# Hybrid DeltaNet and attention layer: triangular inverse from 32x32 blocks on GpSimd, one half-level on TensorE, T by transposition

### What is the reference?

```python
m = jnp.where(strict, jnp.einsum("bhncd,bhnsd->bhncs", k_beta, k) * decay, 0.0)
eye = jnp.eye(CHUNK, dtype=jnp.float32)                      # CHUNK = 64
t_inv = lax.linalg.triangular_solve(eye + m, jnp.broadcast_to(eye, m.shape), left_side=True, lower=True)
u = jnp.einsum("bhncs,bhnsd->bhncd", t_inv, v_beta)
w = jnp.einsum("bhncs,bhnsd->bhncd", t_inv, k_beta * jnp.exp(g_cum)[..., None])
...
def step(state, xs):                                         # over the chunks, in order
    v_new = u_i - jnp.einsum("bhcd,bhde->bhce", w_i, state)
    ...
```

### Which lines change?

The diagonal blocks are now 32x32. Each takes four partitions, and each of these holds every fourth row of U, with a whole copy of the block of A. The substitution has 31 steps instead of 15, in four parts with other GpSimd steps between them, and yields U alone. `expand` lays out U alone, a new VectorE step `turn` transposes 32x32 blocks to get T, and the one level left before the last makes U alone, followed by one more transposition for T's lower block. The transfers follow the new layouts. AQ shares the buffer of E2, small tiles are put into `sm`, and the lists of all five engines are ordered anew.

```diff
-BB = 16
+BB = 32
 NB = P // BB
-LEVELS = 3
+LEVELS = 2
...
+SPLIT = 4
+SUB_PARTS = 4
 GH = NG // HALVES
-HB = P // HALVES
+HB = GH * GC * NB
...
@@ sync: gdump, gread, tput, tget
-                    sp.dma_start(a_scr[g], A[:, GC * g:GC * (g + 1), :].rearrange("p c n -> p (c n)"))\
-                        .then_inc(a_out[g], 16)
+                    for b in range(NB):
+                        rows = slice(BB * b, BB * (b + 1))
+                        dst = bass.AP(a_scr.tensor, a_scr.offset + (g * GC * NB + b) * BB * BB,
+                                      [[BB, BB], [NB * BB * BB, GC], [1, BB]])
+                        sp.dma_start(dst, A[rows, GC * g:GC * (g + 1), rows]).then_inc(a_out[g], 16)
...
+                    for s in range(SPLIT):
+                        dst = A32[first + s:first + GC * NB * SPLIT:SPLIT, :, :].rearrange("q i j -> q (i j)")
+                        sp.dma_start(dst, src).then_inc(a32_in[g // GH], 16)
...
+                    for s in range(SPLIT):
+                        dst = bass.AP(t_scr.tensor, t_scr.offset + (half * HB * BB + s) * BB,
+                                      [[BB * BB, HB], [SPLIT * BB, BB // SPLIT], [1, BB]])
+                        sp.dma_start(dst, U32[s:P:SPLIT, :, :]).then_inc(u_out[half], 16)
...
@@ tensor: z2
+                    pe.wait_ge(turned_t, LEVELS * gi + v + 1)
...
-                            for r in HALF[0:LEVELS - 1 - v]:
-                                pe.matmul(Z[r, c * 32:(c + 1) * 32], Ys[r, c, :], blocks(T_[r, c, :], BB << v, 0),
-                                          start=True, stop=True)
                             for r in HALF:
-                                mm = pe.matmul(Z[r, (GC + c) * 32:(GC + c + 1) * 32], T_[r, c, :],
+                                mm = pe.matmul(Z[r, c * 32:(c + 1) * 32], T_[r, c, :],
                                                blocks(Ys[r, c, :], BB << v, 1), start=True, stop=True)
...
@@ vector
+                elif kind == "turn":
+                    h, g = a
+                    gi = NG * h + g
+                    dve.wait_ge(expanded, gi + 1)
+                    dve.transpose(TU[:, g % 2, 0, :, :].rearrange("p c n -> p (c n)"),
+                                  TU[:, g % 2, 1, :, :].rearrange("p c n -> p (c n)")).then_inc(turned_t, 1)
...
-                        dve.copy_predicated(changed(g % 2, b), level[:, v, :, :].rearrange("p s (q n) -> p s q n", n=b),
-                                            ZB[0][:, 0:2 * GC * 32].rearrange("p (s q n) -> p s q n", s=2, n=b))\
-                            .then_inc(tu, 1)
+                        dve.copy_predicated(changed(g % 2, b), level[:, v, :].rearrange("p (q n) -> p q n", n=b),
+                                            ZB[0][:, 0:GC * 32].rearrange("p (q n) -> p q n", n=b)).then_inc(tu, 1)
...
+                            dve.transpose(T_[32:64, :, 0:32], U_[0:32, :, 32:64]).then_inc(turned_t, 1)
...
@@ gpsimd: sub
-                    for k in range(BB - 1):
-                        below, known = slice(k + 1, BB), slice(0, k + 1)
-                        shape = [HB, BB - 1 - k, k + 1]
+                    for k in range(part * BB // SUB_PARTS, min((part + 1) * BB // SUB_PARTS, BB - 1)):
+                        below, known = slice(k + 1, BB), slice(0, k // SPLIT + 1)
+                        shape = [P, k // SPLIT + 1, BB - 1 - k]
...
-                        pool.tensor_tensor(prod16[on, below, known], A16[on, below, k:k + 1].to_broadcast(shape),
-                                           T16[on, k:k + 1, known].to_broadcast(shape), ALU.mult).then_inc(sub_step, 1)
+                        pool.tensor_tensor(prod32[:, known, below], A32[:, None, below, k].to_broadcast(shape),
+                                           U32[:, known, k:k + 1].to_broadcast(shape), ALU.mult).then_inc(sub_step, 1)
...
-                        pool.tensor_tensor(T16[on, below, known], T16[on, below, known], prod16[on, below, known], ALU.add)\
+                        pool.tensor_tensor(U32[:, known, below], U32[:, known, below], prod32[:, known, below], ALU.add)\
                             .then_inc(sub_step, 1)
...
@@ gpsimd: expand
-                    for side in range(2):
...
-                        op = pool.tensor_tensor(TU[:, g % 2, side, :, :].rearrange("p c (b j) -> p c b j", b=64 // BB),
-                                                rows, mask, ALU.mult)
-                    op.then_inc(expanded, 1)
+                    pool.tensor_tensor(TU[:, g % 2, 1, :, :].rearrange("p c (b j) -> p c b j", b=64 // BB), rows, mask,
+                                       ALU.mult).then_inc(expanded, 1)
```

More of the change, by code:

```diff
@@ L167 @@
[L167 to L171, removed]
@@ L182 @@
[L182 to L185, removed]
+        xb conv xb ba xb dv conv xb dv conv dv conv xb*2 ba*3 dv conv xb ba conv*4 xb*2 ba*2 conv*3 dv xb*2 ba*2
@@ new lines @@
+        dv*4 xb ba xb ba dv*3 xb ba xb dv ba xb ba*2 dv ba dv*6 conv*2 gate conv gate conv*5 dv*7 gram dv kq*4 gram
+        tv kq*4 conv*36 tv gram conv*4 kq*8 conv*3 tv gram conv kq*6 tv kq*10 y kq*2 z2 kq*2 z0*2 sc y z0 sc tk z2
+        z0 y sc*2 s2 z2 s3 z1*4 s1 conv*2 s2 conv*6 y gq oq z2 s3 conv*3 s1 conv pt*2 s2 conv*3 s3 pt*2 conv s1 conv
+        tk pv s2 gram s3 sc conv*6 sc conv s1 y conv*2 s2 z2 conv s3 tv y sc s1 conv*5 sc z2 kq*2 tk gram s2 kq*2
+        conv*6 s3 conv*2 s1 conv*3 s2 pt conv*5 s3 conv*3 gram s1 conv*6 s2 conv tv conv*3 s3 conv*2 s1 conv kq s2
@@ new lines @@
+        kq*4 s3 kq*4 s1 kq*2 s2 kq*2 s3 kq*2 s1 kq*2 s2 y kq*4 s3 z2 kq s1 kq*2 s2 kq*2 tv kq*6 conv*2 y s3 pt*2 s1
+        z2 conv y conv s2 tk z2 gram s3 pt z1*3 s1 z1 y pv z2 s2 sc s3 sc z0*3 s1 sc s2 z0 s3 dv s1 dv s2 dv tv s2
+        dv*2 y s3 tk z2 sc dv y dv*2 conv*7 s3 z2 tk s1 conv dv*7 s2 dv*4 gram dv*13 conv*5 s3 pt conv s1 conv*2 s2
+        conv*6 s3 conv*3 s1 conv*2 s2 conv tv y s3 conv*3 gram conv*2 s1 conv*2 s2 conv s3 conv*2 s1 conv*2 s2
+        conv*3 s3 pt*2 s1 conv*3 s2 pt conv*2 z1*2 pv z1*2 sc s3 z2 sc conv*2 s1 sc conv s2 sc tv conv*2 y conv*3 kq
@@ new lines @@
+        tk kq*3 conv*8 kq*2 pt kq*3 z2 pt*2 gram gq s3 kq*3 pt s1 kq*2 s2 kq s3 kq*5 s1 oq pv kq y kq*2 s2 kq s3 kq
+        z2 s1 kq*2 s2 kq s3 y kq*4 s1 tk kq s2 kq tv gram kq*2 s3 conv*2 s1 conv*2 z0*4 conv*4 sc conv*3 sc conv z2
+        sc y s2 sc z2 s3 dv*3 s1 dv y s2 dv*11 pt s3 pt z2 s1 dv*2 s2 dv s3 tk dv s1 dv*3 s2 dv s2 tv dv conv y
+        conv*2 gram z2 oq conv*5 y dv pt z2 tk s3 dv*3 s3 pt dv s1 dv*2 s2 dv conv s3 conv*2 s1 conv*2 s2 conv*2 s3
+        conv*2 s1 conv*2 s2 conv s3 tv y gq s1 z2 gram s2 pv s3 y sc s1 tk z2 conv sc conv s2 sc s3 conv*2 z1 s1
@@ new lines @@
+        z1*3 conv*4 s2 sc s3 conv*4 s1 kq*2 s2 kq s3 tv kq s1 conv*2 s2 conv s3 conv y conv*2 s1 gram z2 conv*5 s2 y
+        s3 conv tk z2 conv s1 conv*2 s2 conv*3 s3 conv*2 s1 conv*2 s2 conv*2 s3 kq gram s1 tv kq*3 s2 kq s3 y kq s1
+        z2 kq s2 kq y kq s3 z2 pt s1 pt kq*3 s2 pt*2 s3 kq tk kq s1 pv kq s2 kq tv kq s2 s3 kq s3 kq s1 sc kq s2 kq
+        s3 kq*2 s1 kq y kq z2 kq s2 y kq s3 z2 tk s1 sc kq s2 sc s3 kq*3 s1 kq dv*2 s2 sc dv s3 dv*2 s1 dv*2 s2 dv*3
+        s3 dv*3 s1 y dv z2 s2 pt y s3 pt dv pt s1 z2 pt s2 dv s3 dv y dv*2 s1 tk dv*2 s2 dv*4 s3 z2 dv*7 conv y s1
@@ L201 @@
-        wo dv wo s2 wo y dv wo s2 conv wo pv convb s2 ot z0 full ot y s2 tk ex*2 s2 ot prg*4 s2 oq ot pt s1 pt s2 pt
-        s3 s1 pt ot s2 s3 pv ot
+        xq w xq xb xq w xb xq w xb xq w xb xq*3 conv xb*2 xq*2 dv xq convb xb xq xb*2 xq conv xq xb*2 xq convb xq
+        xb*2 dv xb*3 gate*2 dv gate*4 conv convb gbm*2 e2 dv gbm tv gbm kq conv convb conv convb conv convb conv w
+        tv convb conv w convb kq tv conv convb tv kq w y kq full kq w y tk z0 y s2 w ex z1 ex full prg*3 w conv y s2
@@ new lines @@
+        oq prg convb pt*2 s2 w pt*2 conv tk gbm pv s2 convb w gbm conv y s2 full tv y convb conv gbm ex*2 tk convb
+        kq s2 prg*4 conv s2 pt convb conv convb conv w s2 tv conv w convb s2 kq convb s2 kq s2 y full kq s2 tv kq y
+        pt*2 y conv s2 tk gbm pt full w y z1 pv s2 w gbm s1 s2 z0 s3 s1 s2 w convb tv y s2 tk s3 full w ex*2 y dv
+        prg*4 tk conv w s2 convb dv e2 dv gbm dv w pt conv s2 convb conv s2 tv convb y conv s2 convb conv s2 pt*2
+        convb s2 pt conv convb pv z1 full s2 tv ex y conv w tk ex kq prg*4 conv w pt gbm pt*2 kq pt w s2 convb kq oq
@@ new lines @@
+        w y pv s2 convb full s2 kq y tk s2 gbm tv kq w conv z0 w conv y s2 w ex full ex s2 y prg*3 dv prg pt*2 s1 dv
+        s2 tk s3 s1 convb s2 tv convb dv y gbm oq full conv y pt tk convb s2 s3 pt gbm s2 e2 w dv s2 conv s2 convb y
+        tv full s2 pv y tk s2 gbm conv z1 convb s2 ex conv s2 ex kq tv s2 convb prg*3 y prg conv full s2 y tk convb
+        s2 conv w gbm convb s2 conv tv w s2 y convb s2 full kq y w pt s1 pt s2 pt*2 w tk s3 s1 pv s2 kq tv s2 s3 s2
+        e2 kq y full s2 y tk s2 kq s2 ex*2 s2 dv prg*4 y s2 pt y full pt*3 s2 wo*2 y dv tk wo s2 wo dv full wo*2 dv
@@ L203 @@
```

(150 more changed lines are left out.)

102 lines of the change are left out of this document (24 added, 78 removed).

### What does the profiler show before the change?

The page is one execution under the profiler, slowest core; times in us unless marked ns, Lnnn a source line. Parts: engine busy times, 40 slices in busy tenths (PEclk is TensorE's granted clock), DMA queues, the critical chain, the costliest instruction groups (busy, mean ns, idle before and its releaser), DMA issues.

```text
span 696.8 us, 17753 instructions; the slowest of 8 cores (687.6 to 696.8 us)
## 1 busy us (share of the span) xinstructions
PE 666.9 (96%) x6873; PEld 477.5 (69%) x6873; DVE 458.2 (66%) x1140; ACT 329.5 (47%) x775; POOL 218.9 (31%) x473
## 2 busy tenths in 40 slices
PE   5989999999999998999999999999999999999893
PEld 3957944655676667867856677767796776898461
DVE  4899564889576634878366656787625766377754
ACT  5685343356447443583145433764214654554531
POOL 1440020656346125512511135442802621001011
PEclk9998899999999998999999999999999999999997
DMA  8754211243112103320021212201011231134002
GB/s 239 227 152 147 63 28 50 90 93 94 34 35 60 30 16 91 85 84 19 19 51 46 86 52 77 68 27 51 13 22 62 67 85 36 31 124 136 1 4 88
DMA packets 44355, 48.45 MB, mean 70 GB/s; under 512 B 27953, under 2 KB 31985, under 8 KB 44146
## 3 DMA queue, kind: packets, MB, share of 16 engines
q1 hardware_dynamic: 43840, 47.21, 24.1%
q10 hardware_dynamic: 434, 0.13, 0.1%
HBM read 40.21 MB, written 7.11 MB: 68 GB/s over the span
## 4 chain that ended last, share of the span: by engine, by line
PE 84%; DVE 5%; issue 2%; ACT 2%; DMA 1%; POOL 0%; SPq 0%; POOLq 0%; ACTq 0%; DVEq 0%
PE bank L818 50%; PE bank L1034 3%; PE bank L1059 3%; PE bank L1008 3%; PE bank L1090 2%; PE bank L959 2%; PE bank L979 2%; PE bank L1017 2%; PE bank L982 2%; PE bank L992 2%; PE bank L913 2%; PE bank L1046 2%; PE bank L924 2%; PE bank L831 2%; PE bank L963 1%
## 5 line engine op out<-in xcount | busy, mean ns | idle before, releaser
L818 PE MATMUL bank<-xTh,W 128*128 128x512 f16 (+3 forms) x944 | 282.9, 358 | 4.2 <-DVE xTl L1465 2.6
L818 PE MATMUL bank<-xTl,W 128*128 128x512 f16 (+3 forms) x472 | 167.6, 357 | 0.0
L818 PEld LDWEIGHTS bank<-xTh,W 128*128 128x128 f16 x944 | 92.6, 99 | 81.4 <-DVE xTl L1465 3.0
L818 PE MATMUL bank<-W,xTh 128*128 128x128 f16 x1280 | 114.7, 222 | 0.0
L818 PE MATMUL bank<-W,xTl 128*128 128x128 f16 x640 | 111.9, 221 | 0.0
L818 PEld LDWEIGHTS bank<-W,xTh 128*128 128x128 f16 x1280 | 101.2, 99 | 2.2 <-issue 0.8
L818 PEld LDWEIGHTS bank<-xTl,W 128*128 128x128 f16 x472 | 46.9, 99 | 27.5 <-issue 0.3
L818 PEld LDWEIGHTS bank<-W,xTl 128*128 128x128 f16 x640 | 63.5, 99 | 0.0
L1365 DVE SCALAR_TENSOR_TENSOR W<-wst,W 128x512 f16<-128x512 f32 x60 | 43.6, 755 | 26.0 <-ACT W L1097 26.0
L1782 POOL TENSOR_TENSOR A<-A,masks 128x512 f32<-128x512 f32 x16 | 21.1, 1324 | 95.0 <-DMA A<-g_scr 94.5
L1652 DVE CUSTOM_DVE_ANT_0 SC<-bank,keys 128x512 f32<-128x512 f32 (+2 forms) x64 | 38.8, 638 | 15.5 <-PE bank L1034 15.0
(11 more groups left out here) (222 smaller groups left out, 1313.3 us busy)
## 6 DMA issues: line engine op xcount, KB each, us to landing
wst<-in_w SPq DMA_DIRECT2D x30, 512.0 KB, 3.7
SC<-in_x SPq DMA_DIRECT2D x16, 512.0 KB, 5.6
A<-g_scr SPq DMA_DIRECT2D x16, 256.0 KB, 3.3
a_scr<-A SPq DMA_DIRECT2D x16, 256.0 KB, 2.0
wst<-in_w_out SPq DMA_DIRECT2D x4, 512.0 KB, 3.8
Cv<-in_w_out SPq DMA_DIRECT2D x4, 512.0 KB, 4.3
keys<-in_c_keys SPq DMA_DIRECT2D x1, 1024.0 KB, 10.0
A<-a_scr SPq DMA_DIRECT2D x64, 8.0 KB
```

Source lines behind the costliest of these rows:

```text
L818: mm = pe.matmul(dst, lhs, rhs, start=start, stop=stop)
```

### How long did it take before?

| | |
|---|---|
| time, median of 3 | 698.74 us (697.39 to 763.08) |
| the profiled execution's own time | 698.83 us |
| its span on the slowest core (core 3) | 696.8 us |
| spans of the other cores | 687.6 to 691.4 us |
| TensorE busy | 666.9 us, 96% |
| VectorE busy | 458.2 us, 66% |
| ScalarE busy | 329.5 us, 47% |
| GpSimd busy | 218.9 us, 31% |
| chain that ended last, by engine | TensorE 84%, VectorE 5%, issue 2%, ScalarE 2%, DMA 1% |
| TensorE busy in 0 to 35, 35 to 70 us | 26.36, 31.46 us |
| TensorE busy in 70 to 140, 140 to 175 us | 70.00, 33.45 us |
| TensorE busy in 175 to 595 us | 417.64 us of 420 |
| TensorE busy in 595 to 660, 660 to 697 us | 62.70, 25.32 us |

### What was predicted before the run?

The prediction took TensorE to bound the kernel (busy 96%, 84% of the last chain): 698.7 - 30 for freed slots + 2 for holes = 671, rounded to 670 us, between 659 and 684.

### Did it help?

The kernel now needs 2.9% less time.

The changed kernel takes 677.81 us (median of 4 runs, 675.81 to 680.04) against 698.71 us before: the ratio is 0.9708, with a 95% interval of 0.9664 to 0.9752. The kernel is faster by 20.9 us; 670 us was forecast, with a range of 659 to 684.

A forecast was written before the change was run, and what follows sets the result against it.

The forecast's parts named there:

- The main cause of the gain: On TensorE, 384 products of the T side, 256 of 512 U-side and 256 of 512 Y products go, shortening the run.
- The forecast of 30 us: TensorE slots freed: 0.59 + 0.52 + 0.78 = 1.9 us per group of four tiles, over 16 groups 30 us.
- the sums of overlapping busy times (59 us): TensorE's busy sums for the removed products, 32.1 + 16.7 + 10.5 = 59 us, which the prediction called overstated.
- The step that failed: TensorE's projections fill the time until the later first state step, with a few holes: 2 us given back.
- The length of the substitution: On GpSimd, 62 instead of 30 dependent operations per half head, 0.36 us plus 0.08 us each: 27 instead of 13 us.
- its room: The added work sits on engines with room; GpSimd takes 27 us instead of 13 per half head, eight times.
- The first state step: Start of the state chain: it comes some 14 us later, while TensorE has projections to fill that time.
- VectorE's additions: Per group VectorE gets two transposes and loses a predicated copy; it has room, and no separate time was given.
- a doubling as its strongest way to fail: GpSimd's wide strided operations cost twice the old, half head over 50 us, run some 705 us; no chance of its own.

### Why the time fell by 20.9 us and not by 29

**The main cause of the gain was foreseen: TensorE does fewer small products.** It bounded the kernel (96% busy, 84% of the chain that ended last), and the change took 896 of its 6873 products away and 32.9 us of its busy time (666.9 to 634.0, and 30.4 us in the mean of the eight cores). The forecast of 30 us, read from how long a stage held the engine in the timeline and not from the sums of overlapping busy times (59 us), was of the right size. With products of the T side and most of the second level left out of the old kernel and nothing else changed, each of the 768 instructions gone gave 33 ns of busy time, and the kernel took 680.2 us, 0.9726 of the time before.

**The step that failed is what comes back.** The forecast held that TensorE's projections would fill the time of the longer substitution, and gave back 2 us for holes; half of the long substitution's steps cost 14.4 us. With every second step of it left out and all lists as they are, the changed kernel took 663.4 us instead of 677.8, its idle time fell from 44.4 to 33.7 us, and GpSimd's share of the chain from 13% to 1%. TensorE's wait for an expansion, 3.2 to 5.6 us at its longest on each of the eight cores, was then gone on all of them. At 663 us the kernel is 35 us faster than before, nearly all of the 36.9 us of TensorE's busy time that it then lacks against the old kernel. That 677.8 us lies only 8 us above the forecast is in part luck, for two misses offset each other: without the loss the kernel ends 5 us below the 668.7 us that a saving of 30 us gives, and the loss is 12 us more than the 2 us allowed.

**The length of the substitution was sized nearly right.** 27 us per half head were forecast; from its first copy to its last sum it takes 26.6 to 33.9 us, 30.3 us in the mean of eight, against 12.4 to 17.2 us before. The difference from 27 us is other GpSimd steps between its four parts, and the larger shapes' products (393 ns against 354). What was wrong was to judge GpSimd by its room: busy 45% of the span, it is still more than half idle, and yet the expansions came late.

**The first state step was said to come 14 us later, and it came earlier.** The first update of the state is at 172.1 us against 184.3 before, and the first expansion at 142.8 against 148.7, because the substitution itself starts at 99.8 instead of 125.6 us. But TensorE's list now has the product that needs it at a point that is reached at 138.8 us. It waits 4.8 us there, and then runs at half clock until 148.15 us. What counts is the place in the reader's list, not the time of day. With half of the steps in the first head alone the kernel took 666.6 us, 11.2 us less than the changed kernel; with half in the other three alone, 672.0 us, 5.8 us less. The intervals of these two overlap, so that both cost something is shown, and which costs more isn't.

**VectorE's additions were judged rightly.** Two transposes per group cost 436 and 301 ns. Without them the kernel took 676.0 us, not to be told from 677.8, and on top of the halved substitution leaving them out made no difference (663.4 and 663.4 us). In the changed kernel VectorE waited 14.5 us for expansions in its turn step with a state step queued behind it, as before the hole of 1.8 us in TensorE's work at 246 us; but without that step TensorE did the waiting, 8.1 us for expansions instead of 4.8.

**The start and the tail stayed,** which the forecast had taken for granted: TensorE's busy time in the first 70 us is 58.1 us against 57.8 before, and in the last 36.8 us 25.0 us against 25.3.

**What stays open.** Some of it would have been lost anyway: with the products alone taken out of the old kernel, 6 of 26 us came back as idle time. Halving the steps halves both how long the substitution takes and how much GpSimd reads, so delay and contention with VectorE weren't told apart for the whole run; the waits point to the delay. Nor was the new order run with the old substitution, so what the order is worth by itself isn't known. It may be part of the gain: the old kernel with 768 products less, its old lists and its half heads of about 14 us took 680.2 us, while the changed kernel with half of the steps and half heads of 18.6 us took 663.4. Only some 4 us of these 17 us are the 128 products between them (an estimate, at 34 ns each); the rest, the level that is gone and the new lists, isn't told apart.

### What carries over to other kernels?

Moving work from a full engine to an idle one pays by the slots freed on the full one. Read them from the distance between neighbouring instructions in the timeline: the sums of overlapping busy times were 1.8 times too large here (59 against 32.9 us). Then don't ask how busy the other engine is but when its result is due in the reader's list: a chain of 62 dependent operations took 30 us on an engine busy 45% of the time, and cost 14 of the 35 us that would have been gained. Look at the first use above all: shortening the chain there, in a quarter of the work, brought 11 us, and the wait of 4.8 us on TensorE was followed by 4.6 us at half clock.

### What did the runs show of the hardware?

The same operation on GpSimd has two durations. The timeline of GpSimd and VectorE in the first half head, after:

```profile
102.27 0.24 POOL L1808 TENSOR_TENSOR prod<-A,U 128x29 f32<-128x29 f32 x1
102.59 0.24 POOL L1811 TENSOR_TENSOR U<-U,prod 128x29 f32<-128x29 f32 x1
102.63 0.49 DVE L1509 TENSOR_SCALAR Ck<-raw,cw 128x512 f32<-128x512 f32 x1 [0.87 <-ACT raw L1089]
102.92 0.31 POOL L1808 TENSOR_TENSOR prod<-A,U 128x28 f32<-128x28 f32 x1
103.16 2.33 DVE L1512 SCALAR_TENSOR_TENSOR Ck<-raw,cw,Ck 128x512 f32<-128x512 f32 x3
103.30 0.71 POOL L1811 TENSOR_TENSOR U<-U,prod 128x28 f32<-128x28 f32 x1
104.09 0.77 POOL L1808 TENSOR_TENSOR prod<-A,U 128x54 f32<-128x54 f32 x1
104.94 0.70 POOL L1811 TENSOR_TENSOR U<-U,prod 128x54 f32<-128x54 f32 x1
105.72 0.30 POOL L1808 TENSOR_TENSOR prod<-A,U 128x52 f32<-128x52 f32 x1
```

Twenty-eight elements take 0.31 or 0.71 us and some fifty 0.30 or 0.77 us, by whether VectorE is in one of its 0.77 us operations with two 512-element inputs in SBUF. Beside its operation with one such input (102.63) they take 0.24 and 0.31 us. While three with two inputs ran back to back, each operation of GpSimd took as long as one of them. The Trainium skill, SBUF — State Buffer, section "SBUF: two separate sides", says that the port pair which VectorE and GpSimd share is an exclusive lock held for the whole instruction. The trace agrees: 0.71 us beside such an operation, 0.24 us alone. A chain of many small dependent operations on GpSimd is exposed to this at each of its links.

The strided reads and the broadcast over rows on 128 partitions cost no more than the old operations on 64: alone, 28 elements take 0.24 us in both kernels, and 48 elements 0.29 us against 0.28. The forecast's sum had it so, but kept a doubling as its strongest way to fail; it didn't come.
